# Depthwise convolutions on 32x32 squares of the matmul array, and residual rows loaded elsewhere

### What is the reference?

```python
def layer(x, p, ...):                              # x: 2048 prompt rows, 16 x 8 sample rows of 1024, per core
    u = rmsnorm(x) @ w_in                          # [conf_val | conf_gate | q k v | z | beta | a], 3080 columns
    c = causal_dwconv(val * sigmoid(gate), 31)     # 512 channels, 31 taps, then LayerNorm over channels, swish
    q, k, v = split(silu(causal_dwconv(qkv, 4)))   # 1536 channels, 4 taps
    o = gated_delta_rule(l2norm(q), l2norm(k), v)  # 4 heads of 128, chunked; then RMSNorm * silu(z)
    x = x + concat(c, o) @ w_out                   # the residual rows
    gate, val = split(causal_dwconv(rmsnorm(x) @ w_up, 3))   # 5632 channels, 3 taps
    x = x + (silu(gate) * val) @ w_down
    x = x + (p @ w_ple) * sigmoid(x @ w_ple_gate)
    return rmsnorm(x)
# outputs also: last rows of each convolution's input, and the delta-rule state
```

### Which lines change?

Each 128-channel chunk's channels are reordered on the host (`swap`, `up_order`), so that among four chunks every one of the array's sixteen 32x32 squares holds the diagonal of one 32-channel piece. A tap of four chunks becomes sixteen matmuls of 32 rows by 32 columns, each with its own weights. All diagonals of the 31-tap and 4-tap convolutions are made once; those of the FFN convolution per group. The q/k/v convolution runs for four chunks at a time and so has six input buffers, laid in memory that is idle then. From the second block on, residual rows are loaded into the FFN activations' memory as soon as the down projection has read them. The conformer's LayerNorm goes from the end of the projections to among the k and v chunks, and the dense ring gets five banks, the delta rule's three.

```diff
@@ schedule
-    conv = [("cconv", b, k, g) for k in range(4) for g in range(4)] if b else []
+    conv = {2 + 4 * p: [("cconv", b, p)] for p in range(passes(b))} if b else {}
...
-        if 0 < c < 13:
-            yield ("qconv", b, c - 1)
+        if c in (4, 8, 12):
+            yield ("qconv", b, c // 4 - 1)
...
-        if c >= 12:
-            yield ("ln", b, c - 12, 0)
+        if b and 5 <= c < 10:
+            yield ("ln", b, c - 5, 0)
+        if len(rngs(b)) > 1 and 10 <= c < 14:
+            yield ("ln", b, c - 10, 1)
...
-            if i and q % 2:
-                out.append((6 * nt, [("fconv", b, i - 1, q // 2)] + ...))
+            if i and q == 0:
+                out.append((4 * nt, [("fconv", b, i - 1)] + ...))
...
     out += late
+    if b < LASTB:
+        out.append((0, [("xres", b + 1, t) for t in range(sum(BLOCKS[b + 1]))]))
...
-RINGS = {"all": range(8), "dense": range(4), "delta": range(4, 8)}
+RINGS = {"all": range(8), "dense": range(5), "delta": range(5, 8)}
@@ buffers
-    qbp = [sb("qbp%d" % i, [128, 3 + 640], BF16) for i in range(2)]
+    qbps = [[room[:, at + i * 643:at + (i + 1) * 643] for i in range(SLOTS)] for room, at in ((mix_flat, 0), (uniA, 1024))]
-    dgc = [sb("dgc%d" % i, [128, 8, 128], BF16) for i in range(2)]
-    dgq = [sb("dgq%d" % i, [128, 4, 128], BF16) for i in range(2)]
-    dgf = [sb("dgf%d" % i, [128, 4, 3, 128], BF16) for i in range(2)]
+    dgc = sb("dgc", [128, 4, CK, TILE], BF16)
+    dgq = sb("dgq", [128, 12, DK, TILE], BF16)
+    dgf = [sb("dgf%d" % i, [128, 4, FK, TILE], BF16) for i in range(2)]
...
+    def xres(b, t):
+        return uniA[:, t * 2048:(t + 1) * 2048].bitcast(F32) if b else xrow(t)
@@ TensorE, 4-tap convolution
-                    for j in range(DK):
-                        ins = pe.matmul(o[:, 0:n], lhsT=dgq[c % 2][:, j, :], rhs=qbp[c % 2][:, c0 + j:c0 + j + n], start=j == 0, stop=j == DK - 1)
...
+                    for part_s in range(1 + ns):
                         for j in range(DK):
+                            for turn in range(SIDE):
+                                for i in range(SIDE):
+                                    ci = cs[(i + turn) % SIDE]
...
+                                    ins = pe.matmul(o, lhsT=dgq[quad(i), ci, j, :], rhs=x, start=j == 0, stop=j == DK - 1)
@@ TensorE, 31-tap convolution
-                        ins = insp = pe.matmul(o[:, 0:n], lhsT=dgc[g % 2][:, jj, :], rhs=cbp[:, k, c0 + j:c0 + j + n], start=j == 0, stop=j == CK - 1)
...
+                for j in range(CK):
+                    for turn in range(SIDE):
+                        for i in range(SIDE):
+                            kin = (i + turn) % SIDE
+                            o = bank("cconv", b, i, r)[quad(kin), L:L + 128] if ns and p else bank("cconv", b, i, r)[quad(kin), 0:n]
+                            x = cbs[quad(i), kin, 16 * j:16 * j + 128] if ns and p else cbp[quad(i), kin, c0 + j:c0 + j + n]
+                            ins = pe.matmul(o, lhsT=dgc[quad(i), kin, j, :], rhs=x, start=j == 0, stop=j == CK - 1)
@@ TensorE, 3-tap convolution
-                            ins = pe.matmul(o[:, 0:n], lhsT=dgf[ui][:, q, j, :], rhs=ubp(b, i)[:, q, c0 + j:c0 + j + n], start=j == 0, stop=j == FK - 1)
...
+                            for turn in range(SIDE):
+                                for q in range(SIDE):
+                                    qin = (q + turn) % SIDE
...
+                                    ins = pe.matmul(o, lhsT=dgf[ui][quad(q), qin, j, :], rhs=x, start=j == 0, stop=j == FK - 1)
@@ ScalarE and VectorE, q/k/v chunks into the convolution's input
-                        act.wait_ge(*filled("qconv", b, c - 2, last_range(b)))
+                    if c >= SLOTS:
+                        act.wait_ge(*qconv_done(b, c - SLOTS))
...
+                    elif b:
+                        act.wait_ge(*drained("wout", b - 1, sum(BLOCKS[b - 1]) - 1, 1))
@@ VectorE, output projection
-                dve.wait_ge(*done("x_in%d" % t, b))
+                dve.wait_ge(*done("xr_in%d" % t, b) if b else done("x_in%d" % t, 0))
+                if b and t < sum(BLOCKS[b - 1]):
+                    dve.wait_ge(*done("y", b - 1, t))
...
-                    dve.tensor_tensor(out=xrow(t)[:, hs], in0=xrow(t)[:, hs], in1=bank("wout", b, t, h), op=ALU.add).then_inc(*drains("wout", b, t, h))
+                    dve.tensor_tensor(out=xrow(t)[:, hs], in0=xres(b, t)[:, hs], in1=bank("wout", b, t, h), op=ALU.add).then_inc(*drains("wout", b, t, h))
@@ SyncE, residual rows
-                elif t < sum(BLOCKS[b - 1]):
-                    sp.wait_ge(*done("y", b - 1, t))
...
+            elif kind == "xres":
+                t = u[2]
+                sp.wait_ge(*filled("down", b - 1, 1, sum(BLOCKS[b - 1]) - 1))
                 rows = (first_tile(b) + t) * 128
-                sp.dma_start(out=xrow(t), in_=x_s if t >= npt else x_p[rows:rows + 128, :]).then_inc(*landed("x_in%d" % t, b))
+                sp.dma_start(out=xres(b, t), in_=x_p[rows:rows + 128, :]).then_inc(*landed("xr_in%d" % t, b))
```

More of the change, by code:

```diff
@@ L1 @@
 import contextlib
+import itertools
 import numpy as np
@@ L32 @@
 NW = 3
+TILE = 32
+SIDE = 128 // TILE
+SLOTS = 6
 def first_tile(b):
@@ L63, in mix_cols, with passes @@
 def mix_cols(u):
-    return {"z": 32, "glu": 64, "cconv": 32, "ln": 48}.get(u[0], 4)
+    return {"z": 32, "glu": 64, "cconv": 90, "ln": 48}.get(u[0], 4)
+def passes(b):
+    return 2 if BLOCKS[b][1] else len(rngs(b))
 def projections(b):
@@ L102, in projections @@
         yield ("lvl", b, 0, 1)
[L103 to L106, removed]
+        if len(rngs(b)) > 1:
+            yield ("ln", b, 4, 1)
 def beside_first(b):
     out = [("z", b, c) for c in range(4)] + [("glu", b, k) for k in range(4)] + [("histout", b)]
-    for k in range(4):
-        out += [("cconv", b, k, g) for g in range(4)]
+    for p in range(passes(b)):
+        out += [("cconv", b, p)]
     out += [("ln", b, piece, 0) for piece in range(5)]
@@ L176, in ffn_units @@
             out.append((8 * nt, [("up", b, i, q)] + ([("pin", b)] if i == 0 and q == 0 else [])))
-            if i and q % 2:
-                out.append((6 * nt, [("fconv", b, i - 1, q // 2)] + ([("upout", b, i - 1)] if ns and q == 3 else [])))
-    for a in range(2):
-        out.append((6 * nt, [("fconv", b, 10, a)] + ([("upout", b, 10)] if (ns or b == LASTP) and a else [])))
+            if i and q == 0:
+                out.append((4 * nt, [("fconv", b, i - 1)] + ([("upout", b, i - 1)] if ns else [])))
+    out.append((4 * nt, [("fconv", b, 10)] + ([("upout", b, 10)] if ns or b == LASTP else [])))
     late = []
@@ L201, in ffn_units @@
     for t in range(1, nt):
-        out.append((40, [("finsq", b, t - 1), ("finrstd", b, t - 1), ("ple", b, t, 1), ("fin", b, t - 1)] + ([("xin", b + 1, t - 2)] if t >= 2 and b < LASTB else [])))
-    out.append((0, [("finsq", b, nt - 1), ("finrstd", b, nt - 1), ("fin", b, nt - 1)] + ([("xin", b + 1, x) for x in range(max(nt - 2, 0), sum(BLOCKS[b + 1]))] if b < LASTB else [])))
+        out.append((40, [("finsq", b, t - 1), ("finrstd", b, t - 1), ("ple", b, t, 1), ("fin", b, t - 1)]))
+    out.append((0, [("finsq", b, nt - 1), ("finrstd", b, nt - 1), ("fin", b, nt - 1)]))
     return out
@@ L431, in build_once @@
     sg = [sb("sig%d" % i, [128, 512]) for i in range(2)]
-    qbp = [sb("qbp%d" % i, [128, 3 + 640], BF16) for i in range(2)]
-    qbs = [uniS[:, 4416 + i * 176:4592 + i * 176] for i in range(2)]
+    qbs = [uniS[:, 1408 + i * 176:1584 + i * 176] for i in range(SLOTS)]
     qhist = sb("qhist", [128, 12, 3], BF16)
@@ L634, in pe_program @@
             elif kind == "qconv":
-                c = u[2]
-                pe.wait_ge(*done("dgq", b, c))
-                pe.wait_ge(*done("qhead", b, c))
+                cs = range(u[2] * 4, u[2] * 4 + 4)
+                pe.wait_ge(*done("dgq", u[2]))
+                for c in cs:
+                    pe.wait_ge(*done("qhead", b, c))
                 for r, (c0, c1) in enumerate(rngs(b)):
-                    o = take("qconv", b, c, r)
-                    pe.wait_ge(*drained("qkv", b, c, r))
+                    for c in cs:
+                        pe.wait_ge(*drained("qkv", b, c, r))
+                    for c in cs:
+                        take("qconv", b, c, r)
                     n = min(c1, L) - c0
-                    for j in range(DK):
-                        ins = pe.matmul(o[:, 0:n], lhsT=dgq[c % 2][:, j, :], rhs=qbp[c % 2][:, c0 + j:c0 + j + n], start=j == 0, stop=j == DK - 1)
-                    if ns:
+                    for part_s in range(1 + ns):
                         for j in range(DK):
-                            ins = pe.matmul(o[:, L:L + 128], lhsT=dgq[c % 2][:, j, :], rhs=qbs[c % 2][:, 16 * j:16 * j + 128], start=j == 0, stop=j == DK - 1)
-                    ins.then_inc(*fills("qconv", b, c, r))
+                            for turn in range(SIDE):
+                                for i in range(SIDE):
```

(107 more changed lines are left out.)

155 lines of the change are left out of this document (73 added, 82 removed).

### What does the profiler show before the change?

The page is one execution under the profiler, slowest core; times in us unless marked ns, Lnnn a source line. Parts: engine busy times, 40 slices in busy tenths (PEclk is TensorE's granted clock), DMA queues, the critical chain, the costliest instruction groups (busy, mean ns, idle before and its releaser), DMA issues.

```text
span 1657.6 us, 30606 instructions; the slowest of 8 cores (1636.7 to 1657.6 us)
## 1 busy us (share of the span) xinstructions
PE 1404.9 (85%) x9328; PEld 780.7 (47%) x9328; DVE 732.4 (44%) x1279; ACT 596.4 (36%) x1105; POOL 613.5 (37%) x1095
## 2 busy tenths in 40 slices
PE   4877756897989986898999968996999897799995
PEld 2445543444656542344555434553555443355442
DVE  3344545414656453315556354213566525433315
ACT  3442331335434232335444132345444413133204
POOL 4325442563645111654444101652544211343200
PEclk9998857998999997998999989998999999799998
DMA  7640036623535668323434748221443376455461
GB/s 141 147 71 25 13 118 157 106 41 59 102 70 99 133 122 172 75 48 64 77 74 86 160 100 191 52 47 31 84 75 72 63 146 165 85 89 91 73 119 65
DMA packets 31161, 153.66 MB, mean 93 GB/s; under 512 B 3872, under 2 KB 8992, under 8 KB 17184
## 3 DMA queue, kind: packets, MB, share of 16 engines
q0 software_dynamic: 18720, 113.94, 39.3%
q1 hardware_dynamic: 12288, 37.77, 6.9%
HBM read 250.81 MB, written 15.55 MB: 161 GB/s over the span
## 4 chain that ended last, share of the span: by engine, by line
PE 71%; DVE 8%; issue 7%; ACT 6%; DMA 6%; POOL 2%; DVEq 0%; SPq 0%; ACTq 0%; POOLq 0%
PE pb L935 19%; PE pb L968 9%; PE pb L631 7%; PE pb L711 7%; PE pb L949 6%; DMA xt<-x_p 4%; PE pb L643 2%; PE pb L994 2%; PE pb L616 2%; DVE hb L1266 2%; PE pb L806 2%; PE pb L825 2%; PE pb L620 1%; PE pb L922 1%; PE pb L605 1%
## 5 line engine op out<-in xcount | busy, mean ns | idle before, releaser
L935 PE MATMUL pb<-hTf,wr 128*128 128x512 bf16 x1408 | 344.0, 390 | 1.8 <-DVE hTa L1278 1.8
L935 PEld LDWEIGHTS pb<-hTf,wr 128*128 128x128 bf16 x1408 | 134.8, 100 | 142.3 <-issue 17.9
L968 PE MATMUL pb<-wr,uniA 128*128 128x512 bf16 x704 | 158.9, 385 | 9.6 <-issue 5.7
L1787 POOL TENSOR_TENSOR dgf<-ident_b,consts_sb 128x384 bf16<-128x384 bf16 x176 | 142.3, 832 | 0.0
L631 PE MATMUL pb<-hTa,wr 128*128 128x512 bf16 x512 | 126.8, 393 | 8.2 <-ACT tmk L1149 8.2
L1707 POOL TENSOR_TENSOR dgc<-ident_b,consts_sb 128x1024 bf16<-128x1024 bf16 x64 | 119.2, 1869 | 39.3 <-PE pb L711 22.6
L711 PE MATMUL pb<-cbp,dgc 128*128 128x512 bf16 (+2 forms) x620 | 126.1, 343 | 7.5 <-POOL dgc L1707 7.5
L968 PEld LDWEIGHTS pb<-wr,uniA 128*128 128x128 bf16 x704 | 68.8, 99 | 92.4 <-issue 15.0
L1212 ACT ACTIVATE sig<-pb,consts_sb 128x512 f32<-128x512 f32 x110 | 68.4, 623 | 105.5 <-PE pb L949 82.9
L605 PE MATMUL pb<-ident_b,hb 128*128 128x128 bf16 x408 | 37.6, 249 | 77.3 <-DVE hb L1266 65.3
L1161 ACT ACTIVATE PTm<-pb 128x512 bf16<-128x512 f32 x102 | 60.8, 596 | 104.1 <-PE pb L806 103.7
(11 more groups left out here) (337 smaller groups left out, 2584.6 us busy)
## 6 DMA issues: line engine op xcount, KB each, us to landing
wr<-w_up POOLq DMA_DIRECT2D x44, 1024.0 KB, 8.5
wr<-w_in POOLq DMA_DIRECT2D x24, 1024.0 KB, 10.5
wr<-w_down POOLq DMA_DIRECT2D x16, 1024.0 KB, 8.6
xt<-x_p SPq DMA_DIRECT2D x17, 512.0 KB, 11.3
wr<-w_out POOLq DMA_DIRECT2D x8, 1024.0 KB, 8.9
wr<-w_pg POOLq DMA_DIRECT2D x8, 1024.0 KB, 8.9
y_p<-uniC SPq DMA_DIRECT2D x16, 512.0 KB, 3.1
uniC<-x_p SPq DMA_DIRECT2D x13, 512.0 KB, 5.4
```

The source lines that it names most:

```text
L935: ins = pe.matmul(o[:, 0:c1 - c0], lhsT=wbuf(("wu", b, i))[:, kc, q * 128:(q + 1) * 128], rhs=htf(c0, c1)[:, kc, :], start=kc == 0, stop=k ...
L968: ins = pe.matmul(bank("down", b, h, t), lhsT=act_rows(t * 128, t * 128 + 128)[:, k0 + kk, :], rhs=wbuf(("wd", b, h, g))[:, kk, :], start= ...
L1787: ins = pool.tensor_tensor(out=dgf[ui][:, q, :, :], in0=ident_b[:].unsqueeze(1).to_broadcast([128, 3, 128]), in1=fw3[:, :, chunks[q]].unsq ...
```

### How long did it take before?

| | before |
|---|---|
| time, median of 3 (lowest to highest) | 1656.08 us (1655.77 to 1658.71) |
| span of the profiled execution, slowest core | 1657.6 us (cores: 1636.7 to 1657.6) |
| TensorE matmul busy | 1404.9 us, 85%, 9328 matmuls |
| TensorE weight loads busy | 780.7 us, 47% |
| VectorE / ScalarE / GpSimd busy | 732.4 / 596.4 / 613.5 us |
| GpSimd, diagonals of FFN / 31-tap / 4-tap convolution | 142.3 / 119.2 / 51.8 us |
| chain that ended last | PE 71%, DVE 8%, issue 7%, ACT 6%, DMA 6% |
| granted clock, mean of a core | 0.928 to 0.938 |

### What was predicted before the run?

TensorE, busy 1404.9 of 1657.6 us and 71% of the chain that ended last, was taken to bound the kernel. From 1656 us, 150 for the convolutions and 30 for the residual's load came off: 1476 us, range 1395 to 1590.

### Faster or slower?

New time over old: 0.9827, so faster.

The kernel after takes 1627.61 us (1624.24 to 1629.07), against 1656.08 us (1655.77 to 1658.71) before on the same chip: a ratio of 0.9827, 95% interval 0.981 to 0.9843. That is 29 us faster; 180 us were forecast, and the time lies outside the range of 1395 to 1590 us. All times here leave out executions in which the cores of one die ran at a clearly lower granted clock; of the kernel with half of the taps that leaves one execution, of the others two or more.

The account below looks back on a forecast made before the run.

Parts of the forecast that it names:

- Sixteen squares run in about one stream: Convolutions on TensorE: squares with different rows and columns run side by side, so a four-chunk tap needs about 239 ns.
- The number of instructions can spoil it: Convolutions: 7,296 pairs instead of about 1,740; at 60 ns each, sixteen take 960 ns and win nothing; at 15 ns, stream limits.
- The other fear: Small pairs hold the granted clock down, 128-column passes become four times dearer, kernel near 1690 us; chance of slower 0.08.
- 365 us before, 150 us after: Three convolutions on TensorE: about 365 us before, 456 taps at 0.33 us or 150 us after, so 215 us less.
- 0.7 of it reaches the end: Whole kernel: 0.7 of the 215 us less TensorE work shortens it, 150 us, with TensorE 71% of the chain.
- 30 us from the residual's load: Three block borders: earlier loads of residual x rows save 30 of the 48.8 us in the chain of waits.
- A few microseconds either way from the rest: LayerNorm's move, the delta rule's three-bank ring and four banks taken at once: a few microseconds either way; little waits for GpSimd.

### Why was the prediction wrong?

The direction was right, the size was not: 29 us measured, 180 us forecast. **Main cause: the TensorE time that the squares save does not reach the end of the kernel.** With only the residual loads put back, the kernel's ratio to the one before was 0.9968 (0.9934 to 1.0002) instead of 0.9827, so those loads carry about 23 of the 29 us; and with the LayerNorm in the same place, the kernel took 1634.51 us with the 31-tap convolution on squares and 1634.77 us with it on whole 128x128 diagonals (ratios 0.9842 and 0.9857).

- **"Sixteen squares run in about one stream": right where they are fed.** Eight taps of sixteen pairs ran in 2.01 us, 0.25 us a tap of four chunks, against 4 x 221 ns for four whole taps (82.4 us for 372 of them, with each moment charged once). The Trainium skill, "TensorE: Matmul & The Clock Gate", Part 3, Measured speedup vs the span model, has 10.6 times for sixteen squares of 512 columns; what this trace can show is another ratio, that to whole matmuls which already followed each other closely, and it is 3.5 times.
- **"The number of instructions can spoil it": right risk, wrong mechanism and price.** It was priced by the shortest pair, as if TensorE's own handling were the limit. What limits the long passes of the 31-tap convolution is the arrival of instructions: 256 at a time (128 pairs of weight load and matmul), no closer than 3.26 us on any core and in these passes mostly 3.45 to 3.75 us, so 27 ns a pair and more against 16 ns of execution; 20 of the 21 waits there end 1.29 to 1.55 us after a packet of instructions has landed. With half of the columns in the 31-tap convolution the kernel took 1635 us, no less than with all (1628 us); with half of the taps, and so about half of the instructions, 1580 us in its one execution. The other fear was that small pairs hold the granted clock down. The mean of a core did fall, from between 0.928 and 0.938 to between 0.900 and 0.919; that the pairs themselves did it is not shown. The Trainium skill, "TensorEngine Tiling (Array Packing)", Instruction Overhead, puts about 60 cycles on every matmul; that is an estimate of 25 ns at 2.4 GHz. The fed groups here go below that, 16 ns with the weight load, and the measurement decides.
- **"365 us before, 150 us after": the term before was mis-sized.** It added the busy times of groups that overlap; charged once, the convolutions took 289.6 us plus 8.7 us idle before them. After, they take 112.3 us plus 70.5 us idle, 183 us, so the saving was 116 us and not 215. The term after was only 33 us off. (The whole taps were 1,824, a quarter of 7,296, and not about 1,740; no term used that count.)
- **"0.7 of it reaches the end": this step failed most.** Of the 116 us about 6 arrived, give or take 6. With 0.7 of 116 us and its 30 us for the residual's load the prediction would have come to 1545 us, inside its range; this step took it out. In the profile of the kernel after, 42 us came back in the busy time of all other matmuls: about 23 of them because 177 us of that work instead of 132 ran at 1.2 GHz, the rest mostly because 205 of these matmuls instead of 123 have a wait behind them. Another 32 us came back as waits for VectorE before the sums of squares of q and k, and 33 us as other waits, mostly in the delta rule; 23 us of waits before the transposes of normalized rows went away. The share of the chain (71%) says where the engine was last, not what waits behind it.

  Two losses were tied by runs to how the 31-tap convolution is laid out. In block 0 the delta rule runs beside the 31-tap convolution, which was in sixteen pieces before and is in two passes of 15.5 and 12 us after; the stretch grew from 244 to 266 us. With the passes cut into pieces it took 255 us (whole kernel 1613 us), with whole taps in sixteen pieces 249 us. So lumps cost more than pieces; that pieces fill the delta rule's waits is the reading of it. The time of a pass in a lump is not hidden by anything: with half of its taps left out the kernel was 47 us shorter, 33 ns for each pair. The waits before the sums of squares went from 41 us back to 10 us with the 31 taps on whole diagonals between the q/k/v chunks; they stayed at 35 us when only the LayerNorm was put back, and at 39 us with the squares in four pieces.
- **"30 us from the residual's load": right in kind, 23 us measured, give or take 6.** The three loads that the end of the kernel waited for, 49 us in all, left the chain; weight loads, 11 and 12 us at the first two of the three block borders, took part of their place.
- **"A few microseconds either way from the rest": the LayerNorm's move was too small to tell** (ratio 0.9842 with it undone against 0.9827, overlapping intervals). GpSimd's busy time fell by 264 us with the smaller diagonals, and TensorE's 7.5 us of waits for the diagonals of the 31 taps went away. The ring of three banks was not tried alone. How much of the lower clock comes from the gaps in supply and how much from the longer waits is open as well.

### What carries over to other kernels?

Before many small instructions replace few large ones, look at the instruction queue's packets and at what a long run of them needs for each: here 27 ns a pair and more, with 512 columns and with 256. Work spread in pieces among another chain's steps may cost the kernel little of its own time; making it shorter and putting it in one lump can cost more than it frees, so ask of each stretch what fills it afterwards. A wait for "issue" need not be one for instructions: see whether it ends right behind a packet. Add group times of a pipelined engine only after taking the overlap out.

### What did the runs show of the hardware that was not expected?

TensorE's instructions came in packets of 16,384 bytes for 256 instructions; in long passes of squares consecutive groups of 128 matmuls started mostly 3.45 to 3.75 us apart, at full and at half columns. A group began 1.3 to 1.6 us after a packet had landed, and a packet itself took about 1 us of the 3.45; what sets the distance is not shown. The lower clock did not matter there: at half the columns the groups took 2.00 us at the lower level and the distance stayed.

A single VectorE product of two bf16 128x512 operands, 0.42 us as a rule, took 5.68 us while GpSimd built the diagonals for the 31-tap convolution. With the 31 taps on whole diagonals, where GpSimd builds no diagonals for them at that time, none of the 32 such products took over 0.44 us. That the two are tied is read from these times only; the timelines of GpSimd and VectorE, kernel after:

```profile
57.77 7.46 POOL L1749 TENSOR_TENSOR dgc<-ident_t,consts_sb 128x992 bf16<-128x992 bf16 x4
...
59.96 5.68 DVE L1410 TENSOR_TENSOR sqb<-qkvT 128x512 bf16<-128x512 bf16 x1
```
